# Sample attention on eight cores: page keys as the stationary block, key sums by two fp32 products and a resetting scan

**Profile.** The page is one execution under the profiler, slowest core; times in us unless marked ns, Lnnn a source line. Parts: engine busy times, 40 slices in busy tenths (PEclk is TensorE's granted clock), DMA queues, the critical chain, the costliest instruction groups (busy, mean ns, idle before and its releaser), DMA issues.

```text
span 3145.3 us, 55755 instructions; the slowest of 8 cores (3125.0 to 3145.3 us)
## 1 busy us (share of the span) xinstructions
PE 2760.9 (88%) x21398; PEld 1808.0 (57%) x21398; DVE 788.1 (25%) x1622; ACT 857.8 (27%) x1633; POOL 364.9 (12%) x491
## 2 busy tenths in 40 slices
PE   1259999999999999998888888496999999999994
PEld 1136665666666565565555555364666666666662
DVE  0222234444444444331111111023111111111113
ACT  1314066666666665301001100013000000100011
POOL 1001012222222221111111110000000000000000
PEclk9679999999999999999989998698999999999997
DMA  9887688889989988889987786942565344433334
GB/s 185 166 188 126 113 139 148 149 148 160 155 143 162 153 146 143 143 135 99 139 146 134 122 152 126 205 98 56 103 120 92 63 76 93 81 72 68 65 65 107
DMA packets 93712, 391.89 MB, mean 125 GB/s; under 512 B 13320, under 2 KB 21776, under 8 KB 71952
## 3 DMA queue, kind: packets, MB, share of 16 engines
q0 software_dynamic: 66816, 337.67, 65.5%
q1 hardware_dynamic: 26640, 50.65, 5.5%
HBM read 700.72 MB, written 25.21 MB: 231 GB/s over the span
## 4 chain that ended last, share of the span: by engine, by line
PE 82%; DMA 10%; another core or an unknown queue 3%; DVE 2%; ACT 2%; issue 1%; DVEq 0%; ACTq 0%; SPq 0%; POOL 0%; POOLq 0%
PE bank L400 47%; PE bank L468 8%; PE bank L461 7%; PE bank L476 5%; DMA arena<-w_ao 4%; PE bank L501 4%; PE bank L582 2%; PE bank L593 2%; PE bank L555 2%; PE bank L579 2%; PE bank L534 1%; DMA arena<-x_own 1%; DMA arena<-w_o 1%; DMA arena<-w_g 1%
## 5 line engine op out<-in xcount | busy, mean ns | idle before, releaser
L400 PE MATMUL bank<-arena 128*128 128x342 bf16 (+1 forms) x10560 | 1581.6, 311 | 97.5 <-DVE arena L872 34.7
L400 PEld LDWEIGHTS bank<-arena 128*128 128x128 bf16 x10560 | 1028.8, 98 | 632.5 <-issue 108.7
L468 PE MATMUL bank<-arena 128*128 128x256 bf16 (+1 forms) x2176 | 300.3, 274 | 9.2 <-DVE arena L959 7.7
L1053 DVE TENSOR_TENSOR arena<-arena 128x512 bf16<-128x512 f32 (+3 forms) x384 | 212.7, 555 | 303.7 <-ACT arena L800 229.4
L461 PE MATMUL bank<-arena 128*128 128x512 bf16 (+2 forms) x1280 | 277.0, 339 | 8.0 <-DVE arena L943 3.3
L800 ACT ACTIVATE arena<-bank 128x512 bf16<-128x512 f32 (+3 forms) x384 | 188.0, 490 | 273.0 <-PE bank L582 155.9
L859 ACT ACTIVATE arena<-bank 128x342 f32<-128x342 f32 x132 | 60.2, 456 | 705.9 <-PE bank L400 705.9
L468 PEld LDWEIGHTS bank<-arena 128*128 128x128 bf16 (+1 forms) x2176 | 200.5, 98 | 80.5 <-issue 26.7
L785 ACT ACTIVATE arena<-bank,arena 128x512 f32<-128x512 f32 (+3 forms) x384 | 220.9, 575 | 88.7 <-PE bank L555 69.8
L790 ACT ACTIVATE arena<-arena 128x512 bf16<-128x512 f32 (+3 forms) x384 | 200.8, 523 | 35.2
L1142 DVE TENSOR_TENSOR arena<-bank,arena 128x342 bf16<-128x342 f32 x132 | 68.1, 516 | 553.9 <-PE bank L400 553.9
(11 more groups left out here) (127 smaller groups left out, 1360.5 us busy)
## 6 DMA issues: line engine op xcount, KB each, us to landing
arena<-w_mod POOLq DMA_DIRECT2D x48, 1024.0 KB
arena<-w_fi POOLq DMA_DIRECT2D x44, 1024.0 KB
arena<-w_fo POOLq DMA_DIRECT2D x32, 704.0 KB
arena<-x_own SPq DMA_DIRECT2D x8, 2050.0 KB, 73.8
arena<-w_g POOLq DMA_DIRECT2D x16, 1024.0 KB
arena<-w_ao POOLq DMA_DIRECT2D x16, 1024.0 KB
k_own<-arena SPq DMA_DIRECT2D x16, 512.5 KB
y_own<-arena SPq DMA_DIRECT2D x16, 512.5 KB, 10.9
```

The lines of the kernel that those rows point to most:

```text
L400: ins = e.matmul(banks[b][:, 0:nw], lhsT=wv[:, k, col * 128:(col + 1) * 128], rhs=src[:, k, n0:n0 + nw], start=(k == 0), stop=(k == nk - 1))
L468: ins = e.matmul(banks[b][0:tn, 0:256], lhsT=src[:, k, t0:t0 + tn], rhs=wv[:, k, :], start=(k == 0), stop=(k == KC - 1))
L1053: e.tensor_tensor(out=Wb[(t - 1) % 3][:, c0:512], in0=Eb[(t - 1) % 3][:, c0:512], in1=XSb[(t - 1) % 2][:, c0:512], op=ALU.mult).then_inc(s ...
```

**Old kernel.**

| | before |
|---|---|
| time, median of 3 runs | 3144.44 us (3141.77 to 3384.84) |
| profiled execution | 3146.8 us |
| its span on the slowest core (core 7) | 3145.3 us |
| PE (matmul) busy | 2760.9 us, 88% |
| PEld (weight load) busy | 1808.0 us, 57% |
| DVE, ACT, POOL busy | 788.1, 857.8, 364.9 us |
| mean granted clock, core 7 | 0.948 |
| chain that ended last | PE 82%, DMA 10%, DVE 2%, ACT 2% |

**Computes.**

```python
z = einsum('bqhd,bkhd->bhqk', q, k) * HEAD_DIM ** -0.5 + bias
log_keep = log_sigmoid(-z)
suffix = cumsum(log_keep, axis=3, reverse=True) - log_keep    # over the keys
w = exp(log_sigmoid(z) + suffix)
o = einsum('bhqk,bkhd->bqhd', w, v)
```

**Change tried.** For a key page each head's 128 x 128 block of keys is now the stationary block and the head's query is a single moving column. The scores of a chunk lie as 128 keys x (16 heads x 16 pages), half a bank. VectorE adds the bias; exp and ln work on 256 columns. The scan runs along the pages of each key row, reset at each head by a zero in its multiplier, with the running sum of earlier chunks in the first place. Two fp32 products of 256 columns, one with a triangle and one with ones, sum over the keys of a page and over the keys of earlier pages. The weights come out with keys on the partitions, so the transposes, their copy and the old carry are gone. Value products read 32 neighbouring columns of the weights, 16 of them those of the page.

```diff
@@ sample_ops
-            if c >= 1 and i == 3 and c <= 8:
-                seq.append(("turn", c - 1))
@@ buffers
-        m_all, m_before, sel = const([128], F32), const([128], F32), const([4, 4], F32)
+        tri_f, ones_f, sel = const([128], F32), const([128], F32), const([4, 4], F32)
-        qblk = const([16, 32], BF16)
+        qs = const([16], BF16)
+        keep = const([16, 17], F32)
...
@@ TensorE
                     for h in range(H):
-                        ins = e.matmul(banks[6][32 * j:32 * j + 32, m * 128:(m + 1) * 128], lhsT=qblk[:, h, :],
-                                       rhs=page[pg % NPG][:, h * 128:(h + 1) * 128], start=(h == 0), stop=(h == H - 1))
+                        ins = e.matmul(banks[6][:, h * 16 + i:h * 16 + i + 1],
+                                       lhsT=page[pg % NPG][:, h * 128:(h + 1) * 128], rhs=qs[:, h:h + 1], start=True, stop=True)
...
-                    freed[6] = (s_act, ("Es", c))
+                    freed[6] = (s_dve, ("Zs", c))
                 elif op[0] == "carry":
...
-                    ins = e.matmul(banks[b][:, 0:1], lhsT=m_before, rhs=Ss[:, 511:512], start=True, stop=(c == 0))
-                    if c:
-                        ins = e.matmul(banks[b][:, 0:1], lhsT=m_all, rhs=cum, start=False, stop=True)
...
-                    for m in range(4):
-                        ins = e.transpose(out=pb[:, m * 128:(m + 1) * 128], in_=Ws[:, m * 128:(m + 1) * 128], identity=ident_b)
...
+                    e.matmul(banks[b][:, 0:256], lhsT=tri_f, rhs=LKs[:, :, 1:17], start=True, stop=False)
+                    e.matmul(banks[b][:, 0:256], lhsT=ones_f, rhs=Ps[:, :, 0:16], start=False, stop=True).then_inc(s_pe.h, s_pe.tick(*op))
+                    freed[b] = (s_act, ("XSs", c))
...
                     for jj in range(4):
-                        ins = e.matmul(banks[7][32 * jj:32 * jj + 32, :], lhsT=wsb[c % 2][:, m * 128 + 32 * j:m * 128 + 32 * j + 32],
+                        ins = e.matmul(banks[7][32 * jj:32 * jj + 32, :], lhsT=Ws[c % 2].rearrange("p a b -> p (a b)")[:, 16 * i:16 * i + 32],
                                        rhs=page[pg % NPG][:, jj * 512:(jj + 1) * 512], start=(op == ("V", 0, 0)),
                                        stop=(op == ("V", 7, 15)))
@@ ScalarE
-                    e.wait_ge(s_pe.h, s_pe.at(*op))
+                    e.wait_ge(s_dve.h, s_dve.at("Zs", c))
...
-                    e.activation(out=Es, in_=bk(6), func=AF.Exp, bias=bias_s[:, 0:1], scale=1.0).then_inc(s_act.h, s_act.tick("Es", c))
+                    e.activation(out=Es, in_=Zs, func=AF.Exp).then_inc(s_act.h, s_act.tick("Es", c))
...
+                    e.wait_ge(s_pe.h, s_pe.at(*op))
+                    e.activation(out=XSs, in_=banks[bank_of[op]][:, 0:256].rearrange("p (a b) -> p a b", a=16), func=AF.Exp,
+                                 scale=-1.0).then_inc(s_act.h, s_act.tick("XSs", op[1]))
@@ VectorE
+                    e.tensor_tensor(out=Zs, in0=banks[6][:, 0:256].rearrange("p (a b) -> p a b", a=16),
+                                    in1=bias_kp, op=ALU.add).then_inc(s_dve.h, s_dve.tick("Zs", c))
...
+                        e.tensor_copy(out=LKs[:, :, 0], in_=Ps[:, :, 16]).then_inc(s_dve.h, s_dve.tick("car", c))
...
-                    e.tensor_tensor_scan(out=Ss, data0=LKs, data1=LKs, initial=0.0, op0=ALU.add, op1=ALU.max).then_inc(
+                    e.tensor_tensor_scan(out=Ps.rearrange("p a b -> p (a b)"), data0=keep.rearrange("p a b -> p (a b)"),
+                                         data1=LKs.rearrange("p a b -> p (a b)"), initial=0.0, op0=ALU.mult, op1=ALU.add).then_inc(
                         s_dve.h, s_dve.tick("scan", c))
...
-                    e.tensor_tensor(out=Ws, in0=Es, in1=Ss, op=ALU.mult).then_inc(s_dve.h, s_dve.tick("Ws", c))
+                    e.tensor_tensor(out=Ws[c % 2][:, 0:16, :], in0=Es.rearrange("p h k -> p k h"), in1=XSs.rearrange("p h k -> p k h"),
+                                    op=ALU.mult).then_inc(s_dve.h, s_dve.tick("Ws", c))
```

More of the change, by code:

```diff
@@ L194, in attention_plan @@
                 so += 1
-                while so < len(sops) and sops[so][0] in ("carry", "turn"):
+                while so < len(sops) and sops[so][0] == "carry":
                     mine.append(sops[so])
@@ L249, in build_core_program @@
         scT = const([16, 2], BF16)
-        qblk = const([16, 32], BF16)
+        qs = const([16], BF16)
         pidx, iof = const([128], I32), const([1], F32)
         cpst, csst = const([8, 2], F32), const([8, 2], F32)
-        htmp, ncar, cum = const([16], F32), const([1], F32), const([1], F32)
+        htmp = const([16], F32)
+        keep = const([16, 17], F32)
         os_b, sgs, m2s = const([16], BF16), const([16], F32), const([16], F32)
@@ L260, in build_core_program @@
         xo, xq = mem(MG0, [16, TOK], F32), [mem(MG0 + 32768 * i, [16, 512], F32) for i in range(2)]
-        ptb, ones_f, ones_b = mem(QO0, [128], I32), mem(QO0 + 512, [16], F32), mem(QO0 + 1024, [128], BF16)
+        ptb, ones_b = mem(QO0, [128], I32), mem(QO0 + 1024, [128], BF16)
         rstd1 = mem(W0 + 4 * 8192, [TOK], F32)
@@ L275, in build_core_program @@
         page = [mem(PG0 + 4096 * i, [2048], BF16) for i in range(NPG)]
-        Es, LKs, Ss = (mem(SM0 + 2048 * i, [512], F32) for i in range(3))
-        Ws, wsb = mem(SM0 + 2048, [512], BF16), [mem(SM0 + 6144 + 1024 * i, [512], BF16) for i in range(2)]
-        oacc = Es
+        Zs, Es, XSs = (mem(SM0 + 1024 * i, [16, 16], F32) for i in range(3))
+        LKs, Ps = (mem(SM0 + 3072 + 1088 * i, [16, 17], F32) for i in range(2))
+        Ws = [mem(SM0 + 5248 + 576 * i, [17, 16], BF16) for i in range(2)]
+        bias_kp = mem(SM0 + 6400, [16, 16], F32)
+        oacc = mem(SM0, [512], F32)
         oconvT = mem(HO0, [8, TOK], BF16)
@@ L494, in sample @@
                     c, i = op[1:]
-                    j, m = i // 4, i % 4
                     pg = page_at[op]
@@ L510, in sample @@
                     b = bank(op)
-                    ins = e.matmul(banks[b][:, 0:1], lhsT=m_before, rhs=Ss[:, 511:512], start=True, stop=(c == 0))
-                    if c:
-                        ins = e.matmul(banks[b][:, 0:1], lhsT=m_all, rhs=cum, start=False, stop=True)
[L514 to L520, removed]
-                    for m in range(4):
-                        ins = e.transpose(out=pb[:, m * 128:(m + 1) * 128], in_=Ws[:, m * 128:(m + 1) * 128], identity=ident_b)
-                    ins.then_inc(s_pe.h, s_pe.tick(*op))
-                    freed[b] = (s_dve, ("wsb", c))
+                    e.matmul(banks[b][:, 0:256], lhsT=tri_f, rhs=LKs[:, :, 1:17], start=True, stop=False)
+                    e.matmul(banks[b][:, 0:256], lhsT=ones_f, rhs=Ps[:, :, 0:16], start=False, stop=True).then_inc(s_pe.h, s_pe.tick(*op))
+                    freed[b] = (s_act, ("XSs", c))
                 else:
                     c, i = op[1:]
-                    j, m = i // 4, i % 4
                     pg = page_at[op]
-                    e.wait_ge(s_dve.h, s_dve.at("wsb", c))
+                    e.wait_ge(s_dve.h, s_dve.at("Ws", c))
                     e.wait_ge(s_pg[pg % NPG].h, s_pg[pg % NPG].at(pg))
@@ L740, in act_prog @@
                         s_act.h, s_act.tick("q", c, n if n < 2 else "own"))
-                e.wait_ge(s_pool.h, s_pool.at("consts"))
-                e.activation(out=qblk[:, c, c:c + 1], in_=banks[b][:, w:w + 1], func=AF.Identity, scale=QSCALE).then_inc(
+                e.activation(out=qs[:, c:c + 1], in_=banks[b][:, w:w + 1], func=AF.Identity, scale=QSCALE).then_inc(
                     s_act.h, s_act.tick("q", c, 2))
@@ L759, in sample @@
                     c = op[1]
-                    e.wait_ge(s_pe.h, s_pe.at(*op))
+                    e.wait_ge(s_dve.h, s_dve.at("Zs", c))
                     if c:
                         e.wait_ge(s_dve.h, s_dve.at("Ws", c - 1))
-                        e.wait_ge(s_pe.h, s_pe.at("turn", c - 1))
-                    e.activation(out=Es, in_=bk(6), func=AF.Exp, bias=bias_s[:, 0:1], scale=1.0).then_inc(s_act.h, s_act.tick("Es", c))
+                    e.activation(out=Es, in_=Zs, func=AF.Exp).then_inc(s_act.h, s_act.tick("Es", c))
                     e.wait_ge(s_act.h, s_act.at("Es", c))
-                    e.activation(out=LKs, in_=Es, func=AF.Ln, bias=1.0, scale=1.0).then_inc(s_act.h, s_act.tick("LKs", c))
+                    e.activation(out=LKs[:, :, 1:17], in_=Es, func=AF.Ln, bias=1.0, scale=1.0).then_inc(s_act.h, s_act.tick("LKs", c))
                 if op[0] == "carry":
-                    e.wait_ge(s_dve.h, s_dve.at("ncar", op[1]))
-                    e.activation(out=Ss, in_=Ss, func=AF.Exp, bias=ncar[:, 0:1], scale=-1.0).then_inc(s_act.h, s_act.tick("XSs", op[1]))
+                    e.wait_ge(s_pe.h, s_pe.at(*op))
+                    e.activation(out=XSs, in_=banks[bank_of[op]][:, 0:256].rearrange("p (a b) -> p a b", a=16), func=AF.Exp,
```

(36 more changed lines are left out.)

**Estimate beforehand.** TensorE was taken to set the pace where most key pages are scored, and would save some 73 us. Some 60 us in the attention less 8 to 12 us of waits, and little among the gates, left about 54: 3090 us, between 3060 and 3125.

**Effect.** The edit saved 2.7% of the run time.

The changed kernel takes 0.9731 times the time of the kernel before, with a 95% interval from 0.9700 to 0.9762: 85 us less, about 3060 us from 3144.44. The profiled execution took 3055.36 us (before 3146.8). In some executions of either kernel, here and in the experiments, one or both dies run at a lower granted clock; the medians of all ten times (3068.02 us for the changed kernel, 3306.42 us for the one before) hold such executions, and the ratios leave them out.

A forecast was written before the change was run, and what follows sets the result against it.

The forecast's parts named there:

- the key products: In the key pages: 2048 products fall from 139.0 us to 61 us at 30 ns each, so 78 us go.
- the work per chunk: Per chunk: removed transposes save 3 us, the fp32 products cost about 8 us; vector and scalar work shrinks or stays small.
- the gates: Among the gates: TensorE already waits for transfers, so most of the 12 us from 22 key pages turns into longer waits.
- late pages: In the prompt attention: DMA share rises from 0.93 to near 1, bringing 8 to 12 us of waits for pages and weights.
- The other side: In the attention: granted clock falls from 1.00 to 0.92, costing about 80 us; slower by over 2% has chance 0.04.

The follow-up runs named there:

- a second profile: The changed kernel unaltered, timed and profiled again beside the run with new chunk work and old key products: ratio 0.969 (0.9561 to 0.9819), attention 841.3 us.

**Why the prediction was wrong.**

The forecast was 54 us of gain, 3090 us in a range from 3060 to 3125; the measured ratio of 0.9731 is a gain of 85 us, just past the end of the range. The direction and the place were right: TensorE sets the pace of the prompt attention, and there, where 106 of the 128 key pages lie, 919.4 us became 840.4. Sizes were off, all to the same side: in the attention by about 8 us for the key products, 12 us for the work per chunk and 10 us for waits that did not come, and 6 us among the gates.

**The main cause of the gain is the cheaper key page.** Per page the 16 key products and the steps into and out of them cost TensorE 1.09 us beyond the work around them before, and 0.41 us after; 106 pages times 0.68 us are 72 of the attention's 79 us. This has two parts, each shown on its own. Moving one column where 128 were moved takes a product from 57 to 25 ns: with that alone, for 15 of 16 products, the attention fell by 47.6 us. Making the stationary block 128 wide where it was 32, with 128 moved columns kept, cut it by 20.4 us. With both at once it fell by 68.0 us, their sum.

**Term that was too small: the key products.** The prediction priced them by busy time, 68 ns against the 30 ns of the modulation products (full 128x128 blocks with two moved columns), which makes 0.61 us per page or 65 us for 106 pages, where start-to-start times give 0.68 us or 72. Two things lay outside these figures. The step from a 128-wide block into a 32-wide one costs some 0.09 us, and in the trace before it stood in no row of the key products: it was the 244 ns between a prompt score product and the first key product, against 152 ns after. And the pace of full blocks with one column is 25 ns. The modulation products start 25 ns apart too; they come in bursts of 32, and their 30 ns of busy time include the tail of each burst, whose last record lasts 164 ns.

The Trainium skill, "TensorEngine Tiling (Array Packing)", section "Key Properties", says that a change of tiling mode drains the engine. By that rule a page of 32-wide products between 128-wide ones pays twice, and the trace agrees: 0.09 us on the way in and about 0.10 us more until the work behind it starts, 20.4 us in the attention when the width alone was changed. The Trainium skill, "TensorE: Matmul & The Clock Gate", section "Back-to-back issue gap", puts products of 1 to 64 moved columns at a floor of about 25 ns; the trace agrees with 25 ns for 1 column. The same section's sustained figure of about 81 ns for 128 columns is not what this case shows: 57 ns inside a key page before.

**Term with the wrong sign: the work per chunk.** The prediction gave 3 us for the transposes and took 8 for the fp32 products, 5 us of loss in all. The fp32 products did cost that: 8 pairs, each pair four matmuls that start 0.23 us apart, are 7.4 us. But beside the transposes (1.9 us from start to start) they replaced the fp32 products of the old carry, 3.4 us that the prediction left out, so TensorE's own work grew by 2 us and not by 5. And the new chunk work alone, with the old key products, made the attention 8.1 us shorter: TensorE's waits for VectorE at the projections' banks fell from 12.3 to 5.3 us with it. The prediction said that vector work shrinks and drew nothing from it. But TensorE has two banks for its projections here, and each of the six sets of transposes in the attention took one of them until VectorE had copied it out. Behind each of the six TensorE waited for the other bank, 5.8 us in sum, though VectorE was busy only 84 of 200 us; these waits are gone. How much of them was the bank and how much the copy ahead of the eviction was not tested; the copies last 2.5 us together, so most of it should be the bank.

**Term that did not come: late pages.** The prediction let 8 to 12 us of the attention's gain go to waits, because a DMA share of 0.93 would come near 1. The share did reach 1.01, at 164 GB/s, from 900 to 1100 us, and TensorE waited for no transfer in the attention (in a second profile two of eight cores waited once, 1.9 and 1.0 us). With 15 of 16 key products left out, at 170 GB/s, waits for key pages were at most 3.8 us. A share near 1 was no limit here: it even read 1.03 in a stretch of that kernel, on a core that waited for no page.

**Right in kind, too large in size: the gates.** There the waits for transfers did grow, from 69.9 to 77.8 us (86.4 us in a second profile), but of the 15 us that 22 key pages save, 10 us reached the end of the stage; the prediction had kept about 4.

**The other side did not happen.** The fear was that full loads with one column would let the granted clock fall from 1.00 to the 0.92 of the gates. The clock's mean over the attention was 0.99 to 1.00 on every core before and after, and the core means of the whole span (0.942 to 0.957) are those of before (0.943 to 0.951).

The sum for the attention: forecast were 65 us from key pages less 4 us of chunk work, some 60, less 10 us of waits, 50 us; measured were 72 us from key pages and 8 us from chunk work with nothing off for transfers, 80 us, against the 79 us of the two traces.

**What to carry to other kernels.**

Price small products by the distance between starts, from the product ahead of the group to the one behind it, not by busy time over count: a block of another width between full ones cost about 0.19 us per group here, and half of it shows in the neighbour's row. When such a matrix-by-vector product stands among full products, let the big operand be the full stationary block and the vector the single moving column, 25 ns each in place of 57. Where two banks take turns, count what else borrows one of them: a wait can stand behind each such loan though the engine that empties the banks is mostly idle. And test a DMA share near 1 by the waits of the engine that uses the data, not by the share.

**What was not expected of the hardware.**

- Width alone: 16 products with a 32-wide block take 1.00 us plus 0.09 us on the way in; with a 128-wide block and the same 128 moved columns 0.91 us and none. The wider block, four times the data to load, is the cheaper one.
- 128x128 blocks, each used for one column, follow one another at 25 ns. With 32-wide blocks the page of one 128-column and 15 one-column products took 0.51 us, with 128-wide ones 0.44 us.
- The share of the DMA engines reads 1.01 after the change, and 1.03 with most key products left out, on cores where TensorE waits for no transfer in the attention, and the rate still rose from 152 to 164 and 175 GB/s.
